# Two-layer mixer and MoE kernel: the turns and convolutions of the second mixer in another order and in other banks

**Trace summary.** How to read it: one execution, slowest core, us unless ns; L and a number is a source line. 1 busy time by engine, 2 the same in 40 slices (tenths; PEclk the granted TensorE clock), 3 DMA queues, 4 the chain that set the end, 5 groups by cost and what they waited for, 6 DMA issues and landing times.

```text
span 1031.5 us, 9693 instructions
## 1 busy us (share of the span) xinstructions
PE 964.7 (94%) x3828; PEld 526.1 (51%) x3828; DVE 307.1 (30%) x786; ACT 228.0 (22%) x472; POOL 6.1 (1%) x15
## 2 busy tenths in 40 slices
PE   5999999999999999989799999989998999999995
PEld 4744775554543345333285557878545434453431
DVE  3221062321521213121424433554316212121214
ACT  1020243311211112111301433412432121111112
POOL 0000000000000000000000000000000000000000
PEclk9998999999999999999989989989999999999999
DMA  7963243252789999999983423342654899999993
GB/s 232 388 212 146 96 159 126 78 204 81 287 322 402 422 413 422 421 419 419 394 317 125 161 82 132 116 168 75 225 223 181 323 399 423 421 421 422 420 417 119
DMA packets 65657, 278.81 MB, mean 270 GB/s; under 512 B 8700, under 2 KB 9144, under 8 KB 41800
## 3 DMA queue, kind: packets, MB, share of 16 engines
q1 hardware_dynamic: 64136, 271.82, 67.3%
q0 software_dynamic: 1472, 6.31, 1.7%
HBM read 277.04 MB, written 1.06 MB: 270 GB/s over the span
## 4 chain that ended last, share of the span: by engine, by line
PE 84%; DMA 7%; DVE 5%; issue 2%; ACT 1%; SPq 1%; DVEq 0%; ACTq 0%
PE bank L646 79%; DMA ring<-in_moe_w_up 7%; PE bank L997 2%; PE bank L1002 1%; PE bank L1328 1%; PE bank L1046 1%; DVE feat L2163 1%; PE bank L739 1%; ACT feat L1396 0%; SPq L499 0%; DVE feat L2154 0%; PE bank L913 0%; DVE stat L2173 0%; ACT rstd L1396 0%; DVE h L2188 0%
## 5 line engine op out<-in xcount | busy, mean ns | idle before, releaser
L646 PE MATMUL bank<-ring,hT 128*64 128x512 f32 (+1 forms) x832 | 278.4, 607 | 10.4 <-issue 5.1
L646 PE MATMUL bank<-ring,feat 128*64 128x512 f32 x1024 | 226.8, 595 | 7.0 <-ACT feat L1396 4.1
L646 PEld LDWEIGHTS bank<-ring,hT 128*64 128x64 f32 (+1 forms) x832 | 115.6, 165 | 163.0 <-issue 154.3
L646 PE MATMUL bank<-hT,ring 128*128 128x256 f32 x768 | 174.0, 389 | 2.5 <-DVE hT L2180 2.0
L646 PEld LDWEIGHTS bank<-hT,ring 128*128 128x128 f32 x768 | 150.4, 197 | 23.7 <-issue 3.1
L646 PEld LDWEIGHTS bank<-ring,feat 128*64 128x64 f32 x1024 | 78.3, 137 | 145.5 <-issue 134.0
L1396 ACT ACTIVATE feat<-bank 32x512 f32<-32x512 f32 (+2 forms) x136 | 65.8, 500 | 392.4 <-PE bank L646 252.0
L646 PE MATMUL bank<-ring,yT 128*128 128x512 f32 x256 | 112.8, 595 | 0.0
L2163 DVE COPY feat<-bank 32x512 f32<-32x512 f32 x64 | 44.0, 687 | 149.4 <-PE bank L646 148.7
L646 PEld LDWEIGHTS bank<-ring,yT 128*128 128x128 f32 x256 | 47.9, 190 | 55.3 <-issue 55.1
L2154 DVE TENSOR_TENSOR feat<-feat,bank 128x512 f32<-128x512 f32 x16 | 11.0, 688 | 185.2 <-PE bank L646 185.2
(11 more groups left out here) (229 smaller groups left out, 535.4 us busy)
## 6 DMA issues: line engine op xcount, KB each, us to landing
ring<-in_moe_w_up SPq DMA_DIRECT2D x64, 1024.0 KB, 17.1
ring<-in_moe_w_gate SPq DMA_DIRECT2D x56, 1024.0 KB, 15.3
ring<-in_moe_w_down SPq DMA_DIRECT2D x56, 1024.0 KB, 13.4
ring<-in_w_in_ab SPq DMA_DIRECT2D x24, 1024.0 KB, 9.4
ring<-in_w_in_cd SPq DMA_DIRECT2D x24, 1024.0 KB, 11.1
ring<-in_w_out_ab SPq DMA_DIRECT2D x8, 1024.0 KB, 6.0
ring<-in_moe_w_down SPq DMA_DIRECT2D x16, 512.0 KB, 16.8
ring<-in_w_out_cd SPq DMA_DIRECT2D x8, 1024.0 KB, 6.0
```

Of the source, the lines that this page charges most:

```text
L646: return nc.tensor.matmul(o, l, r, start=start, stop=stop)
```

**Timings so far.**

| what | us |
|---|---|
| median of three runs | 1033.3 |
| profiled execution | 1033.3, span 1031.5 |
| TensorE busy | 964.7 (94%) |
| VectorE busy / ScalarE busy | 307.1 / 228.0 |
| decay arguments of group 0 on VectorE (L2336, x8) | 2.71 |
| exponentials of group 0 on ScalarE: table load, then four | 1.28, 1.76 |
| taps of one tile on VectorE (L1903, x3) | 1.52 |
| packets of all DMA queues | 65657 |

**Computes.**

```python
xbc = jax.nn.silu(_causal_conv(sxbc, ssd_conv_w, ssd_conv_b)).astype(f32)      # 2048 channels, 4 taps
xs, bm, cm = _split(xbc, (SSD_DINNER, SSD_GROUPS * SSD_N, SSD_GROUPS * SSD_N))
dt = jax.nn.softplus((sdt + ssd_dt_bias).astype(f32))
a = -jnp.exp(ssd_a_log.astype(f32))
y = _ssd(xs_h * dt, dt * a, bm, cm)            # scores bm*cm, decays exp(cum[t]-cum[s]), values xs*dt
y = (y + ssd_d[:, None] * xs_h) * jax.nn.silu(sz)
y_ssd = _head_norm(y, SSD_GROUPS, ssd_norm_g, False)
```

**Patch.** The two yturns take the alternating bank pairs in place of banks 4 to 7. VectorE does the xs products ahead of the decay arguments of group 0 and the taps of cd8, not behind them. ScalarE does the convolution of cd8 ahead of the exponentials of group 0. `ssd_d` is loaded straight into the layout that is used, by two strided loads, in place of one load and two copies.

```diff
-        ssd_d = sb("ssd_d", [P, SSD_HEADS])
-        ssd_dc = sb("ssd_dc", [P, KC])
+        ssd_d = sb("ssd_d", [P, KC])
...
         pair_job("cd7")
+        pair_job("yturn1_0")
+        pair_job("yturn1_1")
         for hd in range(2, 4):
             job(f"s_gla{hd}", 4 + hd % 2)
         pair_job("cd8")
         for hd in range(2, 4):
             job(f"y_gla{hd}", 6 + hd % 2)
-        job("yturn1_0", 4, 5)
-        job("yturn1_1", 6, 7)
...
-            (ssd_d[:, :], a["ssd_d"].to_broadcast([P, SSD_HEADS])),
+            (ssd_d[0:SSD_HD, :], a["ssd_d"][:, 0::2].to_broadcast([SSD_HD, KC])),
+            (ssd_d[SSD_HD:, :], a["ssd_d"][:, 1::2].to_broadcast([SSD_HD, KC])),
...
# ScalarE
+            conv_unit("cd8", 16, cols_cd, ROWS_CD["conv_w"] + 48, ROWS_CD["conv_b"], 8, 16)
             ssd_exps(0)
-            conv_unit("cd8", 16, cols_cd, ROWS_CD["conv_w"] + 48, ROWS_CD["conv_b"], 8, 16)
             conv_unit("cd9", 20, cols_cd, ROWS_CD["conv_w"] + 48, ROWS_CD["conv_b"], 12, 20)
...
# VectorE
-            step(V.tensor_copy(ssd_dc[0:SSD_HD, :], ssd_d[0:SSD_HD, 0::2]))
-            step(V.tensor_copy(ssd_dc[SSD_HD:, :], ssd_d[SSD_HD:, 1::2]))
...
             y_turns(1, cols_cd, (0, 1))
-            def xs_by_dt():                    # its body, the loop below
+            for n in range(4):
+                for q, b in enumerate(plan[f"xs_turn{n}"]):
+                    wait_ready(dve, f"xs_turn{n}", b)
+                    V.tensor_tensor(heads(xdt[...]), heads(bank[b][:, 0:2 * P]),
+                                    wide(gate_col[...]), ALU.mult).then_inc(stored[b], 1)
...
             ssd_args(0)
             taps("cd8", 16, cols_cd, cw, 16, 8, 16)
-            xs_by_dt()
             ssd_args(1)
             taps("cd9", 20, cols_cd, cw, 16, 12, 20)
```

More of the change, by code:

```diff
@@ L2318, in _ @@
             y_turns(1, cols_cd, (0, 1))
-            def xs_by_dt():
[L2321 to L2330, removed]
+            for n in range(4):
+                for q, b in enumerate(plan[f"xs_turn{n}"]):
+                    wait_ready(dve, f"xs_turn{n}", b)
+                    t, c0 = n // 2, 4 * (n % 2) + 2 * q
+                    heads = lambda x: x.rearrange("p (n d) -> p n d", d=SSD_HD)
+                    nh = 2 * P // SSD_HD
+                    h0 = c0 * P // SSD_HD
+                    wide = lambda x: x.rearrange("p (n o) -> p n o", o=1).to_broadcast([P, nh, SSD_HD])
+                    V.tensor_tensor(heads(xdt[:, t, c0 * P:(c0 + 2) * P]), heads(bank[b][:, 0:2 * P]),
+                                    wide(gate_col[:, 1, t, h0:h0 + nh]), ALU.mult).then_inc(stored[b], 1)
             def ssd_args(g):
@@ L2360, in ssd_gate @@
                     x = feat[:, KC + 2 * g + c, :]
-                    ins = V.scalar_tensor_tensor(out=x, in0=x, scalar=ssd_dc[:, 2 * g + c:2 * g + c + 1],
+                    ins = V.scalar_tensor_tensor(out=x, in0=x, scalar=ssd_d[:, 2 * g + c:2 * g + c + 1],
                                                  in1=bank[b][:, c * SEQ:(c + 1) * SEQ], op0=ALU.mult, op1=ALU.add)
```

**Effect.** New time over old: 1.0127, so slower.

The kernel became slower: 1045.6 us median after the change (1041.8 to 1046.8) against 1032.4 us before, ratio 1.0127 with a 95% interval of 1.0091 to 1.0162, so some 13 us. One of the four runs before took 1054.2 us, 2% above the others; without it their median is 1031.6 us and the ratio of the medians 1.0135, inside the same interval.

A forecast was written before the change was run, and what follows sets the result against it. TensorE was taken to bound the kernel where the change acts. Removed wait -4.1, new waits +3.8 and +5, slow matmuls +1: about +5.7 us, so 1038.5 us, range 1033 to 1044.

The forecast's parts named there:

- The strided load of ssd_d and the two copies saved lie off the path.: Loading of ssd_d: the strided load and the removal of two copies were claimed off the path, with no term in the sum.
- The bank wait: Second mixer, second half of yturn1_1: TensorE waits 3.8 us for cd7's upper bank, given back by its last Silu at 658.66.
- The order's exchange: Second mixer: the 4.12 us wait before the second xs turns goes; TensorE waits some 5 us for cd9 before the scores.
- TensorE's slow start behind the wait: Second mixer, after the new wait before the scores: 1 us more may go to slow matmuls.
- The mixer's sum: Second mixer: wait removed, two new waits and slow matmuls, -4.1 + 3.8 + 5 + 1, about +5.7 us.
- That delays reach the end: After the second mixer: later weights wait for ring slots that TensorE frees, so the delay was expected to reach the end.
- The counter-forecast: Second mixer: cd9's convolution catches up before the scores, new waits come out short, about 1029 us; no separate chance given.

**Why the prediction was right in the mixer and wrong in the sum.**

The change made the kernel 13 us slower (1.0127, 1.0091 to 1.0162), from two causes of like size: two strided loads at the start, which alone cost 1.0072 (1.0048 to 1.0097), and the new banks and order in the second mixer, which alone cost 1.0089 (1.0057 to 1.0122). The two multiply to 1.0162, the top of the interval of the whole. The prediction had the direction right and slower by about 6 us, 1038.5 us, from the second cause alone; the 1045.6 us that were measured lie above its range of 1033 to 1044.

**The step that failed: "The strided load of ssd_d and the two copies saved lie off the path."** The prediction put the load at nothing and gave no reason. For the two copies it holds; for the load it does not. What counts is where it stands in the queue and in how many pieces. Reading every second float for 128 partitions makes 1024 packets of 4 bytes in place of 128 of 64 (the page counts 912 more in all), and they are issued at 19.2 us, directly ahead of the loads of unit ab1, the second unit of weights that layer 0 works through. From 21 to 29 us the DMA engines moved 0 GB/s; ab1's weights, which TensorE wanted at about 31 us, let it start at 35.24, a wait of 4.19 us, and the work after ab1 began 5.75 us late. With the strided loads alone in the old kernel the wait was 4.18 us and the kernel took 1037.7 us against 1031.8. With the same two loads of neighbouring values there was no wait and no loss (ratio 0.9985, 0.9957 to 1.0014), so the small packets are the cause, not the second load; their number (1024 against 128) and their size (4 bytes against 32) changed together and were not told apart. With one of the two strided, 1033.1 us against 1030.6, the wait was 0.68 us: the first half of the small packets ran mostly in the slack that the weight loads had, the second half was paid by TensorE. The Trainium skill, in "DMA: Bandwidth & Descriptors", section "Rules for kernel authors", says that a last dimension that is strided becomes one descriptor per element, and to make it contiguous. The trace agrees, with a difference of 896 packets between the strided and the neighbouring form of the same load.

**The bank wait was right.** It was forecast that the last four of the sixteen transposes of the GLA output, moved to the alternating bank pairs, would wait 3.8 us for the bank that the last Silu of the unit before them (cd7) gives back, and 3.80 us was measured. With the banks alone changed the kernel took 1038.9 us against 1031.8 (1.0064, 1.0038 to 1.0091), and the stretch from the first of these transposes to the first output of the SSD grew by 4.63 us: the wait and the slow matmuls behind it.

**The order's exchange was right.** VectorE now multiplies the transposed xs before it works on the convolution of unit cd8. It was forecast that the wait of TensorE that this removes, 4.12 us between the transposes of xs, would come back as some 5 us before the scores, because VectorE stands idle through all matmuls of cd8 and the convolutions of cd8 and cd9 fall behind. It came back as 5.02 us, with VectorE idle for 15.34 us. With the order alone changed the kernel took 1034.3 us against 1031.8 (1.0030, 1.0007 to 1.0053). TensorE's slow start behind the wait was put at 1 us more. It was 3.1 us with the order alone (scores in 2.90 instead of 1.47 us, cd10's first 32 matmuls in 8.74 instead of 7.07) and 1.8 us in the kernel after (2.56 and 7.77). Part of that replaces the slow matmuls that stood behind the removed wait.

**The mixer's sum was near.** +5.7 us was forecast. The stretch shows 6.28 us in the kernel after and 6.06 with the mixer alone changed; the times say 9 us, with an interval from 6 to 13. Some 2.4 us of the difference stand near 800 to 808 us, in the mixture of experts, which nobody changed: with the mixer alone changed, 16 matmuls behind the same idle time ran at a granted clock of 0.72 and 0.50 where it was 1.00 before. All four kernels with a change in the mixer show a slowdown there (1.3 to 2.5 us) and none of the other four does. Why is open, and each is a single trace; such traces also differ by their granted clock elsewhere (0.94 to 0.98 from 500 to 640 us, before the mixer's change acts), which is some microseconds.

**That delays reach the end was right.** Both parts show in the median of the timed runs, although one begins at 31 us and the other at 663.

The counter-forecast, that cd9's convolution would catch up and the time end near 1029 us, is refuted by the wait of 5.0 us in each of the three kernels with the new order.

**What to carry to other kernels.**

Price a parameter load by its packets and by what stands behind it in the same queue, not by its bytes or by when its data are used: two copies on VectorE (156 and 169 ns, off the path) were cheaper than the 1024 packets that replaced them. If the layout is wanted from the load, keep the last dimension contiguous, or issue it when the stream has slack, which was not tried here.

When an in-order engine is moved to meet a consumer earlier, ask what it no longer does while it waits; and before a unit takes a bank from a rotating pair, look for the last reader of the one before it: here that was the slowest chain of the stretch.

**What the runs showed of the hardware.**

- Packets of 4 bytes pass at about 10 ns each: 818 were counted from 20 to 28.5 us in the kernel with the strided loads alone, at a mean busy share of 0.04 to 0.05. The engines look idle in the share and still hold up everything behind. Whether one engine works or several was not resolved.
- The queue that issues loads stalls too: with the small packets ahead of it, one ring load took 6.24 us to issue, where the one in its place before took 0.51.
- A wait of TensorE of 4 to 5 us costs more than itself. With the order alone changed, after the wait of 5.01 us, the granted clock was 0.62 from 694 to 698 us and 0.53 from 698 to 702, which is 1.2 GHz in place of 2.4 for a good part of the time, and the 40 matmuls in it took 11.64 us instead of 8.54. The Trainium skill, in "TensorE: Matmul & The Clock Gate", section "Part 1: The HAM clock gate", calls the throttled state the default, which activity releases; the fall after the wait and the return to 1.00 from 702 us on agree.
- The same code with the same idle time of TensorE ahead of it (1.42 us) ran at full clock in four traces and at a lower one for some microseconds in four others (0.50 to 0.74 over the slowest four microseconds): eight matmuls took 2.25 or 2.26 us in the ones and 3.19 to 3.78 us in the others.
